# A decoder block on one core: the first weight unit in two halves, and the residual's move into PSUM in two parts

### What is the reference?

```python
h = x * rsqrt(mean(x * x) + 1e-6) * norm_mix            # sum of squares over the 1024 channels
proj = h @ w_in                                          # 33 weight units of 256 columns, 1 MB each
...                                                      # RWKV-7 mixer, dilated attention, merge, w_out
x1 = x + merged @ w_out
logits = rmsnorm(x1) @ router                            # 4 groups, 32 experts
mask = top 2 experts of the top group                    # per token
y = sum of the chosen experts' SwiGLU outputs            # 32 experts, 96 MB of weights
x2 = x1 + y
...                                                      # gated per-layer embedding, final norm
```

### What was edited?

The queue now loads unit 0 in two halves (k = 0 to 3, k = 4 to 7), the first between x's second and third part, the second behind the fourth. The eight products of the sum of squares, until now ahead of unit 0, each go just ahead of the product of unit 0 with the same k. The move of x1 into PSUM is split: the first 128 tokens' part goes where both were, the second behind the position products. Of those, the two that give the count come first, into bank 7, and signal alone; the loads that waited for the move wait for both parts. Two semaphores are merged into one.

```diff
@@ sync
+                if j % 2:
+                    cs = slice((j // 2) * UNIT // 2, (j // 2 + 1) * UNIT // 2)
+                    sp.dma_start(ring[0][:, cs], stream[bass.ds(0, 1), :, cs].rearrange("a p n -> p (a n)")).then_inc(
+                        S("unit_landed0" if j == 3 else "half_landed"), 16)
...
-            unit(0, 0, first=True)
             unit(1, 1, first=True)
...
-            sp.wait_ge(S("x1_moved"), 1)
+            sp.wait_ge(S("x1_moved"), 2)
             sp.wait_ge(S("h2_ready"), NT)
@@ tensor
             pe.wait_ge(S("filled"), 2)
-            for k in range(KD):
-                if k % (KD // XPARTS) == 0:
-                    pe.wait_ge(S("sq_ready"), k // (KD // XPARTS) + 1)
-                m = mm(ps[:, 7, 0:T], ones0, sq[:, k], start=k == 0, stop=k == KD - 1)
-            m.then_inc(S("ssq_done"), 1)
-
...
                 for k in range(KD):
                     if first and c == 0:
+                        if k % (KD // XPARTS) == 0:
+                            pe.wait_ge(S("sq_ready"), k // (KD // XPARTS) + 1)
+                        m = mm(ps[:, 7, 0:T], ones0, sq[:, k], start=k == 0, stop=k == KD - 1)
+                        if k == KD - 1:
+                            m.then_inc(S("ssq_done"), 1)
+                        if k == 0:
+                            pe.wait_ge(S("half_landed"), 16)
+                        if k == KD // 2:
+                            landed(0, 0)
                         pe.wait_ge(S("hT_ready"), k + 1)
...
             def project(n):
-                landed(n, n % RING)
+                if n:
+                    landed(n, n % RING)
...
-            for t in range(NT):
+
+            def move_x1(t):
                 for hf in range(2):
                     m = mm(ps[:, 2 * t + hf], ident, x1[:, t, hf * 512:(hf + 1) * 512], start=True, stop=False, skip_group_check=True)
-            m.then_inc(S("x1_moved"), 1)
+                m.then_inc(S("x1_moved"), 1)
+
+            move_x1(0)
             pe.wait_ge(S("mask_ready"), 1)
             chosen = rt[:, :, EG:36]
+            mm(ps[:, 7, 0:E], C("ones"), chosen[:, 0], start=True, stop=False)
+            mm(ps[:, 7, 0:E], C("ones"), chosen[:, 1], start=False, stop=True).then_inc(S("pos_out"), 1)
             mm(ps[:, 6, 0:E], C("before"), chosen[:, 0], start=True, stop=True)
             mm(ps[:, 6, E:2 * E], C("ones"), chosen[:, 0], start=True, stop=False)
-            mm(ps[:, 6, E:2 * E], C("before"), chosen[:, 1], start=False, stop=True)
-            mm(ps[:, 6, 2 * E:3 * E], C("ones"), chosen[:, 0], start=True, stop=False)
-            mm(ps[:, 6, 2 * E:3 * E], C("ones"), chosen[:, 1], start=False, stop=True).then_inc(S("pos_out"), 1)
+            mm(ps[:, 6, E:2 * E], C("before"), chosen[:, 1], start=False, stop=True).then_inc(S("pos_out"), 1)
+            move_x1(1)
@@ vector
             v.wait_ge(S("pos_out"), 1)
-            do(N.tensor_reduce(stat[:, 0:1], ps[:, 6, 2 * E:3 * E], AX, ALU.max))
+            do(N.tensor_reduce(stat[:, 0:1], ps[:, 7, 0:E], AX, ALU.max))
...
             do(ts(posm[:, :, 0:E], ex, -4096.0, 4096.0, ALU.mult, ALU.add))
+            v.wait_ge(S("pos_out"), 2)
             do(tt(posm[:, :, 0:E], posm[:, :, 0:E], ps[:, 6, 0:NT * E].rearrange("p (t e) -> p t e", t=NT), ALU.add))
```

More of the change, by code:

```diff
@@ L430, in _ @@
                     sp.wait_ge(S("scores_out"), NPAIR)
-                    sp.dma_start(xt_sb, xtok).then_inc(S("ld_x"), 16)
+                    sp.dma_start(xt_sb, xtok).then_inc(S("ld_route"), 16)
                 unit(n, n % RING)
@@ L445, in _ @@
             unit(40, 40 % RING)
-            sp.dma_start(wr, router).then_inc(S("ld_wr"), 16)
+            sp.dma_start(wr, router).then_inc(S("ld_route"), 16)
             sp.wait_ge(S("unit_used"), UNITS - 3)
@@ L1617, in _ @@
             two = lambda b: ps[:, b:b + 2].rearrange("p b n -> p (b n)")
-            v.wait_ge(S("ld_x"), 16)
-            v.wait_ge(S("ld_wr"), 16)
+            v.wait_ge(S("ld_route"), 32)
             tt(wr, wr, bc(moe_column, 36), ALU.mult).then_inc(S("wr_ready"), 1)
```

### What does the profiler show before the change?

The page is one execution under the profiler, slowest core; times in us unless marked ns, Lnnn a source line. Parts: engine busy times, 40 slices in busy tenths (PEclk is TensorE's granted clock), DMA queues, the critical chain, the costliest instruction groups (busy, mean ns, idle before and its releaser), DMA issues.

```text
span 671.9 us, 9819 instructions
## 1 busy us (share of the span) xinstructions
PE 604.9 (90%) x4074; PEld 454.8 (68%) x4074; DVE 267.4 (40%) x431; ACT 222.5 (33%) x335; POOL 109.1 (16%) x83
## 2 busy tenths in 40 slices
PE   6999999899899999989999999799999977785895
PEld 5887789788788999988878987534433332331374
DVE  4269852732621643367552464511111101010373
ACT  2532334132203344445556643411211101110454
POOL 1000050340203200014547810000000000000230
PEclk9999999999989999999999999899999997989998
DMA  8533110010013857516251999999999999999901
GB/s 316 207 125 126 64 62 2 16 47 2 0 63 126 313 188 285 189 63 225 90 189 63 373 391 375 395 397 423 421 421 420 422 421 421 424 421 420 377 1 63
DMA packets 23220, 157.09 MB, mean 234 GB/s; under 512 B 2704, under 2 KB 2832, under 8 KB 4752
## 3 DMA queue, kind: packets, MB, share of 16 engines
q1 hardware_dynamic: 23184, 156.58, 59.2%
HBM read 155.52 MB, written 1.05 MB: 233 GB/s over the span
## 4 chain that ended last, share of the span: by engine, by line
PE 59%; SPq 16%; DVE 11%; DMA 5%; ACT 4%; issue 3%; POOL 3%; DVEq 0%; PEldq 0%; ACTq 0%
SPq L405 10%; PE ps L515 7%; PE ps L580 6%; SPq L413 5%; PE ps L762 5%; PE ps L771 5%; PE ps L805 4%; DMA mem_high<-wd 4%; PE ps L1017 3%; PE ps L497 3%; PE ps L949 3%; PE ps L643 3%; PE ps L890 3%; PE ps L659 2%; PE ps L940 2%
## 5 line engine op out<-in xcount | busy, mean ns | idle before, releaser
L1030 ACT ACTIVATE mem_low<-ps 128x512 f32<-128x512 f32 (+1 forms) x94 | 52.3, 587 | 151.9 <-PE ps L497 39.3
L1353 POOL TENSOR_TENSOR part<-mem_low,part 128x512 fp32r<-128x512 f32 x40 | 55.8, 1396 | 145.8 <-ACT part L1030 143.4
L949 PE MATMUL ps<-mem_low,mem_high 128*32 128x512 f32 x512 | 63.2, 620 | 12.6 <-DMA mem_low<-wgu 12.4
L805 PE MATMUL ps<-part 128*128 128x256 f32 x384 | 50.1, 286 | 0.0
L1030 ACT ACTIVATE mem_high<-ps 128x512 f32<-128x512 f32 (+1 forms) x40 | 20.0, 501 | 90.2 <-PE ps L974 33.3
L580 PE MATMUL ps<-mem_high,mem_low 128*128 128x256 f32 x192 | 46.6, 397 | 1.0 <-ACT mem_low L1030 1.0
L805 PEld LDWEIGHTS ps<-part 128*128 128x128 f32 x384 | 47.0, 191 | 0.2
L1030 ACT ACTIVATE part<-mem_low 128x2048 fp32r<-128x2048 f32 x22 | 41.9, 1906 | 13.0 <-DMA mem_low<-stream 13.0
L940 PEld LDWEIGHTS ps<-mem_high 128*128 128x128 f32 x256 | 32.0, 197 | 19.8 <-issue 19.8
L1346 POOL TENSOR_TENSOR mem_low<-mem_low,mem_high 128x512 f32<-128x512 f32 x20 | 24.0, 1213 | 123.0 <-ACT mem_low L1030 109.1
L580 PEld LDWEIGHTS ps<-mem_high,mem_low 128*128 128x128 f32 x192 | 37.1, 198 | 7.7 <-issue 1.2
(11 more groups left out here) (256 smaller groups left out, 946.7 us busy)
## 6 DMA issues: line engine op xcount, KB each, us to landing
mem_low<-wgu SPq DMA_DIRECT2D x64, 1024.0 KB, 25.4
mem_low<-stream SPq DMA_DIRECT2D x41, 1024.0 KB, 5.0
mem_high<-wd SPq DMA_DIRECT2D x16, 1024.0 KB, 25.8
mem_low<-wd SPq DMA_DIRECT2D x16, 1024.0 KB, 23.1
mem_low<-wpg SPq DMA_DIRECT2D x4, 1024.0 KB, 24.1
mem_high<-crw SPq DMA_DIRECT2D x1, 1280.0 KB, 14.0
mem_low<-xT SPq DMA_DIRECT2D x4, 256.0 KB, 3.9
mem_low<-xtok SPq DMA_DIRECT2D x1, 1024.0 KB, 5.3
```

What stands on the lines that cost most here:

```text
L805: m = mm(ps[:, 6, c * T:(c + 1) * T], w_parts[part_slot(n)][wp][:, k, c * P:(c + 1) * P], hT_parts[hp][:, k], start=k + p == 0, stop=k == ...
L949: m = mm(ps[e * SLOTS:(e + 1) * SLOTS, 6], hg[:, k, e * SLOTS:(e + 1) * SLOTS], gu_w[q][j][e // 2][:, e % 2, k % 2], start=k == 0, stop=k ...
L1030: return A(o, i, ACT.Copy, scale=scale)
L1353: ins = Pg.tensor_tensor(low[:, cs], whole[:, cs], high[:, cs].bitcast(F32), ALU.subtract)
```

### How fast was the old version?

| | |
|---|---|
| time, median of 3 (lowest to highest) | 673.43 us (669.83 to 674.17) |
| profiled execution, its time and its span | 673.77 us, 671.9 us |
| TensorE busy | 604.9 us, 90% |
| VectorE, ScalarE, GpSimd busy | 267.4, 222.5, 109.1 us |
| DMA | 157.09 MB, mean 234 GB/s; slices 22 to 37 of 40 at 373 to 424 GB/s |
| first of the five position products starts | 430.10 us |

### Faster or slower?

New time over old: 1.0053, so slower.

The kernel after takes 677.31 us (671.99 to 678.90, 20 runs), the kernel before 673.40 us (669.83 to 675.60, 20 runs). The ratio is 1.0053, with a 95% interval of 1.0038 to 1.0068. So it is slower, by 3.9 us by the medians and 3.6 by the ratio; this is within 1%, but above the range of the prediction. The five lowest of the 20 times are 672.0 to 674.2 us after and 669.8 to 671.3 before, the five highest 678.0 to 678.9 and 674.2 to 675.6, so it is not that a few executions were late. The profiled executions took 673.77 us before and 677.96 us after, with spans of 671.9 and 676.2 us.

A forecast was written before the change was run, and what follows sets the result against it. TensorE was taken to bound the kernel up to the expert stage, its weight stream from about 440 us. Sum: 673.4 + 1.2 (head) - 0.5 (routing) = 674.1 us; predicted 674.0, range 671.0 to 676.5.

The forecast's parts named there:

- the interleaving delays the scale: Head: sums of squares for k = 5, 6, 7 fall behind the last half's landing; hT complete at about 19.0 instead of 15.80.
- 2 us of slack: Head: hT is complete at 15.80, 2 us before the second unit's products ask for it at 17.79.
- a shift of the head moves the end in full: Whole kernel: TensorE bounds it up to the expert stage, then the weight stream, so early shifts reach the end in full.
- The last sum of squares comes three products of unit 0 and three sums after the landing, at about 13.5: Head, after the last half lands: these products and sums take 2.7 us, so hT is complete at about 19.0.
- the 0.45 us of a product: Head, unit 0: 32 records take 7.17 us, so each of its 16 products was priced at 0.45 us.
- the order's share, 1.2 us at unit 1: Head: with hT complete at about 19.0, the second unit starts 1.2 us late, and all behind it.
- I take 0.5 us off: Routing: three of five position products leave the count's way, 0.7 us; with perhaps a short delay left, 0.5 us gained.
- The later issue of one down load costs nothing, as the queue is full: Weight loads at the routing: issuing one down load later costs nothing, since the queue is full till 440 us.
- The way named as the strongest to a slower end: Routing: half-clock moves take 3.4 us, count read behind them, gather 2.5 us late; with last half 0.5 us later, about 678.

### Why was the prediction wrong: the sums of squares became late by almost twice what it said?

The prediction was 674.0 us (its sum gives 674.1) with a range of 671.0 to 676.5, within 1%. The kernel took 677.3. The main cause is that the sums of squares now stand in turn with the products of unit 0, and that both run at half pace up to 12.6 us. In the profiled executions that makes the root of the scale start at 16.10 us instead of 10.25, hT complete at 21.65 instead of 15.80, and unit 1 start at 21.70 instead of 17.79. With the sums put back ahead of unit 0, and the halves and the routing left as changed, the kernel took 673.24 us, ratio 0.9996 (0.9970 to 1.0022) to the kernel before. With the order left as changed, but the pace brought up by sixteen idle products, it took 674.42 us, ratio 1.0023 (0.9996 to 1.0051).

Point by point:

- **That the interleaving delays the scale, that 2 us of slack stand in between, and that the rest goes to unit 1: right.** The root came 5.85 us later, the slack took 2.0, and unit 1 came 3.91 us later. By another execution with the old head, in which unit 1 started at 19.03 us, it would be 2.67 later; the medians of the times, 3.9 us apart, agree with the first.
- **That a shift of the head moves the end in full: right in these two executions.** The mask of chosen experts, 410 us behind, came 3.92 us later (433.74 against 429.82), the profiled span grew by 4.3 us and the median by 3.9. With the head changed and the routing as before the kernel took 677.16 us.
- **"The last sum of squares comes three products of unit 0 and three sums after the landing, at about 13.5": the step that failed.** It ended at 16.06. I took the 0.45 us of a product from a stretch where TensorE already ran fast, and took the products ahead of the second half's landing as done by then. In the kernel after a product takes 0.85 us until about 12.6 us and 0.43 after it. So TensorE, which I had waiting for the second half, was itself the chain from 7.10 us on, and products that I had put ahead of the landing came behind it: the first product with the second half started at 13.30 us, where with fast products it had to wait for the landing and still started at 10.59. With sixteen idle products put where TensorE waits, in the order of the kernel after, a product took 0.43 us from 7.73 us on. The last sum ended at 13.40 us, hT was complete at 19.0, both close to the predicted times, unit 1 started at 19.05, and the time was 674.42 us. So of the 5.85 us by which the root is late, 2.66 are pace (16.10 against 13.44) and 3.19 are order. The prediction had the order's share, 1.2 us at unit 1, and had nothing for the pace, which is worth 2.65 us there (21.70 against 19.05). The order's share is 1.26 us against the profiled execution of the kernel before (19.05 against 17.79) and about zero against the one that started unit 1 at 19.03. By the medians it is 1.3 us, with an interval that includes zero. So it is not shown that the 1.2 was right.
- **Why the pace was slow.** 0.85 and 0.43 us for a product of 256 columns in fp32 are TensorE's two levels, 1.2 and 2.4 GHz: at 184 us of the kernel before, where the granted clock reads 0.50, six such products took 5.37 us, and in an execution in which it read 1.00 there they took 2.87. In the kernel after, ahead of the first sum at 5.26 us TensorE had done nothing, and between 6.45 and 7.10 us it waited for the first half. The Trainium skill, in "TensorE: Matmul & The Clock Gate", section "Part 1: The HAM clock gate", calls the halved clock the default state, which activity releases. The run with idle products agrees: they were all that was added, and its first sum of squares, at 4.95 us, took 0.60 us where it took 1.19 without them; in the kernel after the fast pace came at about 12.6. In the kernel before the slow products were sums of squares (8 in 5.39 us). The last two could not start before 8.90 us, when x's last part had been squared, and the last ended at 10.21; two at 0.43 us would have ended at 9.76, so by this estimate the slow pace cost the root some 0.45 us, and 2 us of slack stood behind it. In the kernel after eight sums and seven products of unit 0 stand in the same chain, and no slack is left behind them.
- **Routing, "I take 0.5 us off", for a count of passes that comes 0.7 us sooner: not found.** With the routing part alone the kernel took 671.85 us, ratio 0.9991 (0.9965 to 1.0017). In the trace of the kernel after, the count was ready 0.24 us sooner after the mask, not 0.7 (1.91 against 2.15 us to its last operation), as its position products ran at half clock, 0.43 us apart instead of 0.22. The second pair of moves took 3.44 us instead of 2.7, at first again at half clock, and the gather came 5.48 us after the mask instead of 4.31. It then ran at full clock and took 1.95 us instead of 3.24, which gave this back: the next gate and up weights were asked for 9.34 us after the mask, against 9.85.
- **"The later issue of one down load costs nothing, as the queue is full": not borne out in the trace.** The load went out at 439.65 us, 5.7 us behind the mask. From 434 to 444 us the stream moved 383 GB/s, where the kernel before moved 423 from 430 to 440. Over 10 us this is some 0.95 us of transfer by estimate. By the end of the stream little of it is left: it ended 194.08 us after the mask against 193.77. It stays open how much of this is the load's issue, as the other runs here end their stream 191.4 to 195.2 us after the mask.
- **The way named as the strongest to a slower end (moves at half clock, the count of passes read only behind them, the gather 2.5 us late) was the wrong one.** Half clock did come in the second moves, but TensorE loaded the gather's weights from 438.88 us on, while the moves still ran to 439.62, so that the count was not read behind them. The gather came 1.2 us later after the mask. Of the 3.9 us, 2.65 came from half clock 420 us earlier, in the first products of the kernel.

That the halves cost nothing of their own is shown only together with the routing, and only within the interval, 0.30% faster to 0.22% slower. x's third part landed 1.7 us later with them (8.06 against 6.36 us), but unit 1 started at 18.70 us with halves and sums first, and at 19.03 in an execution whose head was that of the kernel before.

### What carries over to other kernels?

Before work is interleaved "into the wait", ask which of the two results another engine waits for: here the eight sums fed a chain of 5.6 us on ScalarE and VectorE that unit 1 needs, and the products they were mixed with fed nothing that was due sooner. Price the first products of a kernel at the pace that the profile shows at that place, not at the pace of a later row of the same shape; work that stood under a wait or had slack behind it can be slow for free, and is no longer so once it is moved.

### What did the runs show of the hardware that had not been expected?

- **The granted clock's column reads 1.00 where products run at half pace.** Windows of the kernel after read 1.00 at 9 to 10 us, where each product took 0.85 us. At the head of a kernel the pace of a known shape is the surer reading.

```profile
9.00:10.00 1.00, 1.00 (x4) 0.82 (x3) 0.31 (x2) 0.33 (x1) 0.00 (x0) 1.00 0.99 381
...
13.00:14.00 1.00, 1.00 (x7) 0.87 (x6) 0.00 (x0) 0.00 (x0) 0.00 (x0) 1.00 1.07 454
```

- **The same work at 184 to 192 us runs at half clock in some executions and not in others.** In the profiled execution of the kernel before:

```profile
184.00:188.00 4.00, 4.00 (x10) 3.19 (x10) 1.68 (x4) 0.00 (x0) 0.00 (x0) 0.50 0.02 4
```

and in that of the routing part alone, whose program is the same up to there:

```profile
184.00:188.00 4.00, 4.00 (x24) 3.27 (x23) 1.68 (x4) 0.00 (x0) 0.00 (x0) 1.00 0.02 4
```

The second did 24 records where the first did 10. Six products of one shape, in the execution with the drop and in that without:

```profile
184.05 5.37 PE L580 MATMUL ps<-mem_high,mem_low 128*128 128x256 f32 x12
```

```profile
184.51 2.87 PE L580 MATMUL ps<-mem_high,mem_low 128*128 128x256 f32 x12
```

TensorE has waits just ahead of it, but in both (2.72 and 2.43 of 4 us busy from 180 to 184 us), so what decides is open. Of the six profiled executions here three had the drop. In these the mask came 412.0, 412.0 and 412.2 us after the start of unit 1, in the others 409.7, 409.8 and 410.2, so the drop is worth some 2 us at the mask. That is part of the spread of single executions (669.8 to 675.6 us before, 672.0 to 678.9 after), but not all of it: the three without the drop took 670.85, 673.05 and 673.80 us. The profiled executions of before and after both had it, so their traces can be compared.
- **Sixteen products whose result nothing uses brought unit 1's start forward by 2.65 us.** They ran while TensorE had nothing else to do, and the first products behind them took 0.43 us instead of 0.85.
